# fp32 keys, values and P V, a folded DFT, paired maxima and one list of calls per engine

### Which function is being tuned?

```python
SEQ, CTX_LEN, D_MODEL = 2048, 256, 1024          # 8 query heads, 2 key/value heads of 64, 4 Fourier groups of 128
shift, scale, gate = modulation(c, w_mod, b_mod)
h  = rmsnorm(x, norm_g) * (1 + scale[:, None]) + shift[:, None]
hc = rmsnorm(ctx, norm_g) * (1 + scale_c) + shift_c
p  = h @ w_in                                    # q | k | v | attention gates | Fourier | Fourier gates
q = apply_axial_rope(rmsnorm(split_heads(p[..., Q0:K0], 8), q_g), cos, sin)
k = apply_axial_rope(rmsnorm(split_heads(p[..., K0:V0], 2), k_g), cos, sin)
v = split_heads(p[..., V0:GA0], 2)               # k_ctx, v_ctx likewise from hc, without rope
attn = blocked_gqa(q, concat(k, k_ctx), concat(v, v_ctx))       # softmax(q k / 8) v, everything float32
four = real(fft2(fu, axes=(positions, channels), norm='ortho')) @ w_f      # per group
y = concat(attn * silu(ga), four * silu(gf))
out = rmsnorm(x + gate[:, None] * (y @ w_o), final_g)
```

### Which lines change?

- Keys and values are projected in plain fp32 (one product instead of three); the splits of the tokens and of `w_kv` are gone. The scores keep their high and low parts. The head norms and rotations go by units of four tiles, and the gain is folded into the rope table.
- P V is plain fp32: one exponential, values of head dimension 64 as weights, the two key tiles of a pair into the two column halves of the array (PSUM partitions 0 to 63 and 64 to 127). The sums of P come from adding the probability tiles on GpSimd (pairs 1, 2, 3, 5, 6, 7) and VectorE (4, 8), and one product with ones per block. Six probability buffers instead of three.
- The DFT: the eight folds of 128 rows are weighted and summed on VectorE into two accumulators, and 8 x 2 products follow, behind the queries.
- Maxima: two row halves of the array take two heads' queries (K = 64 each) into two banks, and one reduction reads both.
- One list of calls per engine, in another order; loads go in another order too, with three row buffers for `x_fold`; the output weights' high part comes in four transfers.

```diff
-                nc.tensor.matmul(cos_out(c), even[:, cols], k.coef_c[:, t, :], start=(t == 0 and c % 3 == 0),
-                                 stop=(t == FT - 1 and (c % 3 == 2 or c == KD - 1)))
+        def dft(c):
+            if c == 0:
+                pe.wait_ge(s.acc, 14)
+                ...
+            for part in range(2):
+                last = nc.tensor.matmul(z_ps(c), k.folded[:, part, c * P:(c + 1) * P], k.coef[:, part, :], start=(part == 0),
+                                        stop=(part == 1))
+            last.then_inc(s.dft, 1)
...
-                    last = split_matmul(nc.tensor, out, k.xt_hi[i % 4][:, c, :], k.xt_lo[i % XT_SLOTS][:, c, :],
-                                        k.w_kv_hi[:, c, :], k.w_kv_lo[:, c, :], c == 0, c == KD - 1)
+                last = nc.tensor.matmul(kv_tile(g)[:, e, :], k.xt[i % XT_SLOTS][:, c, :], weights[:, c, :], start=(c == 0),
+                                        stop=(c == KD - 1))
...
+        def fold_add(t):
+            x = rows_in(t)
+            for a in range(2):
+                fold = 2 * t + a
+                ...
+                for part in range(2):
+                    factor = k.fold[:, part * FOLDS + fold:part * FOLDS + fold + 1]
+                    out = k.folded[:, part, :]
+                    ...
+                    nc.vector.scalar_tensor_tensor(out, x[:, a, :], factor, before, ALU.mult, ALU.add).then_inc(s.acc, 1)
...
-            nc.scalar.activation(k.prob_hi[J % 3][:], score_out(J)[:], ACT.Exp)
-            nc.scalar.activation(k.prob[J % 3][:], score_out(J)[:], ACT.Exp).then_inc(s.exp, 1)
+            nc.scalar.activation(k.prob[J % PROBS][:], score_out(J)[:], ACT.Exp).then_inc(s.exp, 1)
...
-            nc.tensor.matmul(hi_ps, k.v3[:, kvh, kt, 0:2, :].rearrange("p a d -> p (a d)"), hi, start=first, stop=final)
-            nc.tensor.matmul(lo_ps, k.zero_one[:], hi, start=first, stop=False)
-            last = nc.tensor.matmul(lo_ps, k.v3[:, kvh, kt, 1:3, :].rearrange("p a d -> p (a d)"), lo, start=False, stop=final)
+            for e in range(2):
+                last = nc.tensor.matmul(values_out(b)[e * HD:(e + 1) * HD, :], k.v[:, kvh, 2 * j + e, :],
+                                        k.prob[J % PROBS][:, e * QB:(e + 1) * QB], start=(j == 0), stop=(j == PAIRS - 1))
+            last.then_inc(s.pv, 1)
...
+        return tensor.tensor_tensor(k.prob_sum[:], before, k.prob[(b * PAIRS + n) % PROBS][:], ALU.add)
...
+            nc.vector.tensor_tensor(k.query_sum[:], k.prob_sum[:, 0:QB], k.prob_sum[:, QB:2 * QB], ALU.add).then_inc(s.folded, 1)
...
+            nc.tensor.matmul(sum_out(b), k.ones[:], k.query_sum[:], start=True, stop=True).then_inc(s.totals, 1)
...
-    nc.tensor.matmul(max_bank(k, b, u)[:, 0:MAX_CHUNKS[kc]], block_queries(k.q_hilo, b)[:, qt * P:(qt + 1) * P],
-                     k.keys[:, 2 * b // (HQ // HKV), 0, key0:key0 + MAX_CHUNKS[kc]], start=True, stop=True).then_inc(s.max_full, 1)
+    for h, (queries, rows) in enumerate(((k.q_negm, slice(0, HD)), (k.q_hilo, slice(HD, P)))):
+        tile = block_queries(queries, b)[rows, h * OWN + e * P:h * OWN + (e + 1) * P]
+        last = nc.tensor.matmul(out[:, h, :], tile, k.keys[rows, kvh, 0, key0:key0 + n], start=True, stop=True)
+    last.then_inc(s.max_full, 1)
...
-    nc.vector.reduce_max(k.chunk_max[:, qt, kc:kc + 1], max_bank(k, b, u)[:, 0:MAX_CHUNKS[kc]], X_AXIS).then_inc(s.max_free, 1)
+    nc.vector.reduce_max(k.chunk_max[:, e:QB // P:OT, kc], max_banks(k, MAX_CHUNKS[kc]), X_AXIS).then_inc(s.max_free, 1)
```

More of the change, by code:

```diff
@@ L205, in allocate, with unit_groups, unit_tiles, evacuated @@
     return namedtuple("Buffers", buf)(**buf)
-def project(nc, k, d, s, block):
-    bank = k.bank
+def unit_groups(t):
+    return (CTX_G,) if t == FT else (2 * t, 2 * t + 1)
+def unit_tiles(t):
+    return 2 if t == FT else 4
+def evacuated(t, last=1):
+    before = sum(len(unit_groups(other)) for other in KEY_ORDER[:KEY_ORDER.index(t)])
+    return before + (1 if t == FT else last + 1)
+def row_kind(r):
+    if r < EARLY_GATES:
+        return "gate", r
+    if r < EARLY_GATES + GROUPS:
+        return "fourier", r - EARLY_GATES
+    return "gate", r - GROUPS
@@ L327, in _ @@
-        load_mod_gate(KD - 1)
+        load_mod(0)
+        load_mod(1)
+        load_mod(2)
+        load_mod(3)
+        load_small()
+        load_key_weights()
+        load_xt(0)
+        load_xt(1)
+        load_xt(2)
+        load_xt(3)
+        load_mod(4)
+        load_mod(5)
+        load_xt(4)
+        load_mod(6)
+        load_xt(5)
+        load_mod(7)
+        load_xt(6)
+        load_rows(0)
+        load_xt(7)
+        load_xt(8)
+        load_rows(1)
+        load_xt(9)
+        load_xt(10)
@@ new lines, in _ @@
+        load_xt(11)
+        load_rope()
+        load_xt(12)
+        load_xt(13)
+        load_rows(2)
+        load_xt(14)
+        load_rows(3)
+        load_xt(15)
+        load_xt(16)
+        load_rows(4)
+        load_xt(17)
+        load_query_weights()
+        load_gate(0)
+        load_coef()
+        load_gate(1)
+        load_gate(2)
+        load_gate(3)
+        load_gate(4)
+        load_gate(5)
+        load_mod_gate(0)
+        load_gate(6)
+        load_gate_bias()
+        load_mod_gate(1)
@@ L398, in _ @@
-        for n in range(2, GATES):
-            weight_low(n)
+        query_rstd(0)
+        key_unit(3)
+        weight_low(2)
+        query_rstd(1)
+        weight_low(3)
+        weight_low(4)
+        weight_low(5)
+        zero_gate()
+        weight_low(6)
+        weight_low(7)
+        load_out_high(2)
+        fourier_gate()
+        pool_add(0, 1)
+        pool_add(0, 2)
+        pool_add(0, 3)
+        pool_add(0, 5)
+        pool_add(0, 6)
+        pool_add(0, 7)
+        load_out_high(3)
@@ new lines, in _ @@
+        row_out(11)
+        exponentials(0, 0)
+        exponentials(0, 1)
+        exponentials(0, 2)
+        exponentials(0, 3)
+        exponentials(0, 4)
+        exponentials(0, 5)
+        exponentials(0, 6)
+        exponentials(0, 7)
+        exponentials(0, 8)
+        exponentials(1, 0)
+        exponentials(1, 1)
+        exponentials(1, 2)
+        exponentials(1, 3)
+        exponentials(1, 4)
+        exponentials(1, 5)
+        move_halves(0)
+        exponentials(1, 6)
+        fourier_high()
@@ new lines, in _ @@
+        denominator(0)
+        exponentials(1, 7)
+        exponentials(1, 8)
+        exponentials(2, 0)
+        exponentials(2, 1)
+        exponentials(2, 2)
+        move_halves(1)
+        exponentials(2, 3)
+        exponentials(2, 4)
+        exponentials(2, 5)
+        exponentials(2, 6)
+        exponentials(2, 7)
+        exponentials(2, 8)
+        denominator(1)
+        exponentials(3, 0)
+        exponentials(3, 1)
+        exponentials(3, 2)
+        gate_out()
+        exponentials(3, 3)
@@ L596, in _ @@
+        move_halves(2)
+        exponentials(3, 4)
+        exponentials(3, 5)
+        denominator(2)
+        exponentials(3, 6)
+        exponentials(3, 7)
+        exponentials(3, 8)
+        move_halves(3)
+        attended_high(0)
+        denominator(3)
+        attended_high(1)
     @block.vector
@@ L836, in _ @@
+        w_o_low(7)
+        dve_add(2, 8)
+        fold_sum(2)
+        w_o_low(0)
+        invert(1, 0)
+        w_o_low(1)
+        add_halves(2)
+        invert(1, 1)
+        w_o_low(2)
+        dve_add(3, 4)
+        invert(2, 0)
+        invert(2, 1)
+        attended_gate(0)
+        add_halves(3)
+        dve_add(3, 8)
+        fold_sum(3)
+        w_o_low(3)
+        attended_low(0)
+        invert(3, 0)
+        invert(3, 1)
+        attended_gate(1)
+        attended_low(1)
     @block.tensor
@@ new lines, in key_value_tile, with keys_values, channel_product, key_transpose @@
+            return last
+        def keys_values(g, e):
+            last = key_value_tile(g, e)
+            if e:
+                last.then_inc(s.kv, 1)
+        def channel_product():
+            pe.wait_ge(s.fourier_in, 32)
+            for i in range(2):
+                nc.tensor.matmul(m_ps[i], k.chan[:, i, :], k.wf[:].rearrange("p g c -> p (g c)"), start=True,
+                                 stop=True).then_inc(s.m, 1)
+        def key_transpose(t):
+            v = KEY_ORDER.index(t)
+            pe.wait_ge(s.k_rot, v + 1)
+            if v == 0:
@@ new lines, in total, with gate_broadcast @@
+        def total(b):
+            pe.wait_ge(s.folded, b + 1)
+            if b == NB - 1:
+                pe.wait_ge(s.den, b)
+            else:
+                pe.wait_ge(s.att_sum, b + 1)
+            nc.tensor.matmul(sum_out(b), k.ones[:], k.query_sum[:], start=True, stop=True).then_inc(s.totals, 1)
+        def gate_broadcast():
+            pe.wait_ge(s.gate_acc, KD)
+            pe.wait_ge(s.max_free, max_use(NB, 0))
+            for i in range(2):
+                last = nc.tensor.matmul(bank[i], k.ones[:], k.gate_acc[:, i * 512:(i + 1) * 512], start=True, stop=True)
```

(156 more changed lines are left out.)

1830 lines of the change are left out of this document (924 added, 906 removed).

### What does the profiler show before the change?

The page is one execution under the profiler, slowest core; times in us unless marked ns, Lnnn a source line. Parts: engine busy times, 40 slices in busy tenths (PEclk is TensorE's granted clock), DMA queues, the critical chain, the costliest instruction groups (busy, mean ns, idle before and its releaser), DMA issues.

```text
span 368.2 us, 4371 instructions; the slowest of 8 cores (351.2 to 368.2 us)
## 1 busy us (share of the span) xinstructions
PE 310.0 (84%) x1645; PEld 252.9 (69%) x1645; DVE 234.1 (64%) x335; ACT 185.0 (50%) x280; POOL 153.6 (42%) x109
## 2 busy tenths in 40 slices
PE   2546999573989997999997998699999999879991
PEld 1116997463989884468797996478878778567880
DVE  1028361588787757567747209977884895798645
ACT  1116913566574668345031337546855956954411
POOL 0023304877776440446033518323552374492300
PEclk9855999857898986888886888888888999999998
DMA  6999999994451938030089309600504600000003
GB/s 156 311 329 326 320 304 340 317 318 167 137 205 37 309 142 257 0 97 18 2 223 316 146 2 281 231 2 10 219 0 160 241 0 2 1 0 0 2 0 114
DMA packets 12408, 55.62 MB, mean 151 GB/s; under 512 B 1083, under 2 KB 1507, under 8 KB 11236
## 3 DMA queue, kind: packets, MB, share of 16 engines
q1 hardware_dynamic: 11348, 51.16, 42.9%
q0 software_dynamic: 1040, 4.19, 3.6%
HBM read 54.30 MB, written 1.05 MB: 150 GB/s over the span
## 4 chain that ended last, share of the span: by engine, by line
PE 51%; DVE 17%; issue 9%; DMA 9%; ACT 7%; SPq 3%; POOL 1%; DVEq 0%; POOLq 0%; ACTq 0%
DMA xf<-in_x_fold 7%; PE bank_pair L949 5%; PE bank_pair L975 5%; PE bank_pair L1124 4%; PE bank_pair L74 4%; PE bank_pair L76 4%; PE bank_pair L75 4%; PE bank_pair L1391 3%; PE bank_pair L1392 3%; PE bank_pair L1393 3%; PE bank_pair L1371 3%; PE bank_pair L1370 3%; DVE chunk_max L1131 3%; DVE prob_lo L1284 3%; DMA w_gate<-in_w_mod 2%
## 5 line engine op out<-in xcount | busy, mean ns | idle before, releaser
L1179 POOL TENSOR_TENSOR prob_lo<-prob,prob_hi 128x1024 fp32r<-128x1024 f32 x16 | 41.8, 2614 | 55.0 <-ACT prob L1227 55.0
L1131 DVE TENSOR_REDUCE chunk_max<-bank_pair 128x1 f32<-128x512 f32 (+1 forms) x80 | 48.7, 630 | 21.5 <-PE bank_pair L1124 20.5
L1226 ACT ACTIVATE prob_hi<-bank_pair 128x1024 fp32r<-128x1024 f32 x36 | 36.8, 1023 | 34.6 <-PE bank_pair L1371 34.6
L74 PE MATMUL bank_pair<-w_kv_hi,xt_hi 128*128 128x256 f32 x128 | 38.9, 304 | 9.2 <-DVE w_kv_lo L611 6.5
L341 POOL TENSOR_TENSOR xt_lo<-xt,xt_hi 128x1024 fp32r<-128x1024 f32 x8 | 21.2, 2646 | 51.2 <-ACT xt_hi L407 51.2
L1124 PE MATMUL bank_pair<-keys,q_hilo 128*128 128x512 f32 (+1 forms) x80 | 35.1, 441 | 7.1 <-DVE chunk_max L1131 6.8
L75 PE MATMUL bank_pair<-w_kv_lo,xt_hi 128*128 128x256 f32 x128 | 38.2, 298 | 0.0
L76 PE MATMUL bank_pair<-w_kv_hi,xt_lo 128*128 128x256 f32 x128 | 38.1, 297 | 0.0
L1227 ACT ACTIVATE prob<-bank_pair 128x1024 f32<-128x1024 f32 x36 | 36.7, 1019 | 0.0
L1391 PE MATMUL bank_pair<-prob_hi,v 128*128 128x512 f32 x72 | 30.8, 428 | 4.8 <-POOL prob_lo L1179 4.4
L363 POOL TENSOR_TENSOR w_lo<-w_raw,w_hi 128x1024 fp32r<-128x1024 f32 x8 | 19.2, 2404 | 36.7 <-ACT w_hi L488 36.6
(11 more groups left out here) (182 smaller groups left out, 751.6 us busy)
## 6 DMA issues: line engine op xcount, KB each, us to landing
xf<-in_x_fold SPq DMA_DIRECT2D x5, 2048.0 KB, 15.8
xt<-in_x_t SPq DMA_DIRECT2D x18, 512.0 KB, 18.5
w_mod<-in_w_mod SPq DMA_DIRECT2D x8, 1024.0 KB, 19.6
w_raw<-in_w_gates SPq DMA_DIRECT2D x8, 512.0 KB, 7.3
w_gate<-in_w_mod SPq DMA_DIRECT2D x8, 512.0 KB, 7.8
w_o_hi<-in_w_o POOLq DMA_DIRECT2D x1, 4096.0 KB, 16.4
w_o<-in_w_o SPq DMA_DIRECT2D x2, 2048.0 KB, 9.9
w_q<-in_w_query SPq DMA_DIRECT2D x1, 2048.0 KB, 10.6
```

The lines of the kernel that those rows point to most:

```text
L74: pe.matmul(out, lhs_hi, rhs_hi, start=first, stop=False)
L1131: nc.vector.reduce_max(k.chunk_max[:, qt, kc:kc + 1], max_bank(k, b, u)[:, 0:MAX_CHUNKS[kc]], X_AXIS).then_inc(s.max_free, 1)
L1179: nc.gpsimd.tensor_tensor(k.prob_lo[J % 3][:], k.prob[J % 3][:], k.prob_hi[J % 3][:].bitcast(F32), ALU.subtract).then_inc(s.lo_pool, 1)
```

### How fast was the old version?

| | before |
|---|---|
| median of 3 runs | 370.39 us (370.07 to 373.25) |
| span of the profiled execution's slowest core | 368.2 us (cores 351.2 to 368.2); of the executions only 370.07, 370.39 and 373.25 us are on record as times |
| PE busy | 310.0 us (84%), x1645 |
| DVE busy | 234.1 us (64%), x335 |
| ACT busy | 185.0 us (50%), x280 |
| POOL busy | 153.6 us (42%), x109 |
| DMA | 55.62 MB, mean 151 GB/s |
| granted TensorE clock, slowest core | 0.852 of full speed |

### What happened to the run time?

Faster: a run takes 12.9% less time than it did.

| | before | after |
|---|---|---|
| median | 370.74 us (370.07 to 373.25, 5 runs) | 324.39 us (323.46 to 336.47, 5 runs) |
| ratio of the undisturbed runs | | 0.8708, 95% interval 0.8656 to 0.8759 |
| span of the profiled slowest core | 368.2 us | 321.6 us (execution 323.46 us) |
| PE busy | 310.0 us | 281.4 us |
| granted clock of that core | 0.852 | 0.969 |

The kernel became 46 us faster. The stages are read on core 0, whose clock was not lowered in either profile.

What follows compares the result with a forecast made beforehand. The prediction took transfers to bind until the last tokens arrive and TensorE to bind attention. 370 - 33 + 13 - 23 + 3 = 330, plus 4 for unplanned waits, gave 334 us, range 315 to 356 us.

Steps and rivals of the forecast that it cites:

- four stage terms: Whole kernel: -33 to the queries, +13 to the first scores, -23 in attention, +3 at the end.
- The front end: Start to queries: without token splits transfers bind, fp32 token products fit under them, queries at 110 us, a gain of 33.
- From queries to first score: Folded DFT (9 us) and the second block's maximum (about 4) move behind the queries: +13.
- Attention: TensorE-bound stage: value products -14, paired or moved maxima -9, waits -4, four totals +4, together -23.
- the value products: Attention: fp32 products in two column halves run side by side, some 40 us against 54 us: -14.
- the maxima: Attention: maxima in paired rows and moved ones save TensorE time: -9.
- waits: Attention: less waiting, -4.
- the totals of the probabilities: Attention: the four totals add +4.
- unplanned waits: Whole kernel: 4 us added to the sum of 330 for the new order.
- The end: After the last value product: keeps its shape, perhaps +3 for GpSimd's chain of sums.
- The other side: Attention: neither columns nor rows overlap, value products cost 78 us, time about 378 us; slower was given 0.03.

### Why was the prediction right?

The prediction was 334 us with a range of 315 to 356; the kernel took 324.39 us. The way was right, and three of its four stage terms were near, but inside two of them the reason or the sizes were wrong, and in attention they cancelled, which is luck.

**The main cause.** TensorE gets to the queries earlier, and in attention it no longer waits for the low part of the probabilities; fewer column passes there come second. On a core whose clock was not lowered the first query product came at 108.4 us instead of 145.5 (-37; -33 in the median of all cores), the stretch from there to the first score grew from 70.0 to 88.3 us (+18), first to last score fell from 115.4 to 92.7 us (-23), and the end stayed (31.5 and 31.2 us): -42. The other 4 to 5 us of the 46 go with the clock: before, the slowest core had 0.852 of it, after 0.969. Executions with no core lowered took 364.31 to 366.14 us before and 323.46 to 324.39 us after, 40 to 43 us apart; in later executions, with pairs of cores lowered, it was 370.06 against 335.63 us, 34 apart.

**The front end: right in size, wrong in reason.** The prediction said that the splits of the tokens made transfers wait, and that without them transfers would bind and the queries come at 110 us, 33 earlier. They came at 108 to 112 us on all cores, and the queues of core 0 were busy 97% of the front end instead of 76%. But the prediction gave it to the splits alone. With plain fp32 keys and values put alone into the old kernel it took 366.2 us beside 370.2, which is within the noise of the medians and 6 to 8 us at the same clock, and the queries still waited until 131 to 141 us: TensorE, busy 19.7 and 20.0 of 20 us, had become the limit, since the fp32 products joined the DFT's. With most of the DFT's products left out as well it took 356.8 us and the queries came at 127 to 131 us. So both parts are needed, and 13 to 14 us of gain are shown for them together. Of the rest, 19 us from there to the new kernel's queries, room in PSUM is 3 us (with four banks instead of six for keys and values the queries came that much later on the same chip). The remaining 16 us have no experiment of their own, and their cause stays open. The traces show two candidates. One is the old chain of key steps on VectorE and squares on ScalarE, on which TensorE waited once it had less to do. The other is the row buffers: on core 0 of the old kernel the queue of loads stood 42.0 us for row buffers that the DFT's products had to set free, longer than the 28.0 us for token buffers that the prediction spoke of; it still stood 24.8 us with most of those products left out, and 12.8 us in the new kernel, with three row buffers that the folds on VectorE set free. Which of the two it is, or the rows' new order, isn't shown.

**From queries to first score: +13 predicted, +18 measured** (+12 on the slowest cores of the two profiles, 143.6 to 218.3 and 111.7 to 198.2 us). The DFT's products and about half of the second block's maxima did move there; the 32 DFT instructions were busy 8.2 us where 9 were counted. The excess is waits and what followed them. Behind the front end VectorE is busy 19.76 of each 20 us from 100 to 140 us with folds, keys and the low part of the own rows, and TensorE waits 4.7 us for that low part and 2.2 us for rotated queries. In all TensorE idled 9.9 us in this stage against 7.6 before, and was busy 78.4 us against 62.4 at a mean clock of 0.92 against 0.98: 16 us more instead of 13. Part of the front end's gain was given back here.

**Attention: -23 predicted, -23 to -26 measured, from other terms.** The prediction took -14 for the value products, -9 for the maxima, -4 for waits and +4 for the totals of the probabilities.

The waits were the term that was mis-sized. The old kernel without the subtraction that makes the low part of the probabilities, with as many products, took 360.0 us instead of 370.2, and its scores ran 99.6 us instead of 115.4 on a core whose clock was not lowered: -16, not -4. Of this, 10.6 us are idle time of TensorE and 5.2 us are busy time of the same 431 instructions. From there to the new kernel's 92.7 us only -7 is left for all the products together.

The value products gained less than said. The two column halves do run side by side: with both products in one half a core with an unlowered clock took 349 us instead of 320. But a pair is 1.01 us, with 0.09 us of change of form ahead of it and 0.11 us behind it when scores stand on both sides, against six old products at 0.233 us, 1.40 us; 36 pairs give -7 to -10, an estimate from these spacings.

The pairing of maxima gained nothing. The row halves do run side by side, and on one half the kernel was 9 us slower, but the old full-array products were as cheap: 0.23 us each, 0.47 us for two, against 0.42 us for a pair and 0.11 to 0.20 us of change of form. Of the 60 old maximum products in attention 8 to 10 moved ahead of it, about 2 us.

The totals and the sums' chain cost what was said: the three totals in this stage are about 1.1 us each, and TensorE never waited for GpSimd's sums.

The change of form is seen in the spacing: two score products in a row start 0.23 us apart, the last one ahead of a maximum or value pair 0.32 us, the first one behind it 0.34 us. The Trainium skill, page "TensorEngine Tiling (Array Packing)", section "Key Properties", says that a change of tiling mode drains the engine. By that rule, the trace agrees, with about 0.1 us a change.

**The order of calls was not in the prediction, and it pays.** With each value product two pairs behind its scores, as in the old kernel, the time was 343.4 us, 15 more than the new kernel with four banks for keys and values, 328.2 us on the same chip, whose attention takes as long as the new kernel's (92.8 us). The new order doesn't hide the exponential; it puts value products between the maxima of the next block, whose one pair of banks makes each wait for a 1.24 us reduction. Of the 20 us that attention grew by on one core, 6.6 were waits and 13.9 longer instructions at a lower clock. The chance of such a loss was in the 4 us that the prediction added for unplanned waits; the real order needed none of it.

**The end: +3 predicted, nothing measured.** Output products of finished heads stand around the last sums and fill that chain; that they alone hide it wasn't tried.

The other side, neither halves overlapping at about 378 us, was judged by four column quarters in the old trace, 0.056 us an instruction. Without the overlap of the column halves alone the kernel takes 366 us, so the chance hung on that one row, and it was read rightly.

### What carries over to other kernels?

Taking splits off three engines moves the limit, it doesn't remove it: count what the freed engine does next, here the DFT on TensorE. Ask the queue of loads what it waits for before naming the cause of slack transfers: here it was row buffers for 42 us and token buffers for 28. To size a wait, leave out the work that is waited for and keep the rest: 11.5 us of idle time were worth 16. Compare a packed product with the full-array form that it replaces and not with itself in series: fp32 values in two column halves cost 1.1 to 1.2 us against 1.4 us and paid a little, maxima in two row halves cost the same as before or more. Where a product waits for a reduction of its own bank, put long independent products between, because the gap costs twice, once as a wait and once as a lower clock behind it.

### What did the runs show of the hardware?

- TensorE was granted 0.81 of full speed (of 2.4 GHz) over long stretches in which it was busy 20.00 of 20 us, on some cores and not on others of the same execution. In the 11 executions of the new kernel both cores of a neighbouring pair (0 and 1, 2 and 3, and so on) were lowered or neither was. With value products in one half 76 of 88 cores were lowered, with the kernel after 28 of 88, 11 executions of each; but these ran on different chips, and the unchanged old kernel was lowered on 66 of 104 cores on the chip of the first and on 14 of 56 on a chip of the second, so it isn't shown that the variant is the reason. The Trainium skill, page "TensorE: Matmul & The Clock Gate", section "What's actually happening", tells of a peak-current limit that takes a whole die to 13/16 of the clock once dense products run on a third core of it, and holds it while they last. The level agrees with the 0.81; that a whole die is taken doesn't hold here, since core 1 kept 1.00 beside cores 2 and 3 at 0.81 in the same 60 us of one execution, and core 0 did too. The measurement decides.
- Behind three waits of 2.4 us together the granted clock was 0.50, the lower level of 1.2 GHz, from 215 to 225 us on one core. On another, behind three such waits, four value products took 1.91 us instead of 1.01 us.
- Two 64-row products on the same row half take 0.74 us at 0.81 of the clock, which is 0.60 us at full clock, more than two of 128 rows at full clock, 0.47 us.
